# The gate product of a PEER layer as one 256-column FP32R matmul per token, with its low half copied by ScalarE

## The chip, the cores and the metric

The kernel runs on one core of one Trainium2 chip. The metric is the device time of one execution in microseconds; the number given for a kernel is the median of its runs. Besides it there is one profiled execution, from which all views of the trace come.

## The reference

The reference is a decoder trunk of two layers over 256 tokens of width 1024. Each layer has a mixer (attention, a linear recurrence and a state space branch) and then a feed-forward part called PEER. Only PEER is touched by the change:

```
x = x + peer_ffn(rms_norm(x, ffn_norm_g[l]), peer_w_q[l], peer_sub_keys[l], peer_u[l], peer_v[l])
...
s1, i1 = lax.top_k(s[..., 0, :], PEER_TOPK)        # 16 of 128 keys, first half
s2, i2 = lax.top_k(s[..., 1, :], PEER_TOPK)        # 16 of 128 keys, second half
...
eidx = jnp.take_along_axis(cidx, pos, axis=-1)     # i1 * 128 + i2, 16 experts a head, 8 heads
g = jax.nn.softmax(sc, axis=-1)
act = jax.nn.gelu(jnp.einsum('bchkd,bcd->bchk', u[eidx], hb).astype(jnp.float32))
return jnp.einsum('bchk,bchkd->bcd', (g * act).astype(hb.dtype), v[eidx])
```

There are 128 * 128 experts. Each token chooses 8 * 16 = 128 of them, each with a gate value g.

## The kernel before

All work is written out by hand per engine, with semaphores; each engine works through its own list, and nothing is scheduled by a tool.

PEER is computed densely. Instead of gathering experts, the kernel multiplies all experts with all tokens and weights the result with a dense gate matrix that is zero where a token did not choose an expert. Experts are handled in 128 units m of 128 experts. For each unit a `u_unit(m)` on TensorE multiplies the unit's 128 x 1024 weights (`xr`, loaded by DMA, split by ScalarE into `xr_hi` at L1733 and by GpSimd into `xr_lo` at L1738) with all 256 tokens: 8 tiles times three FP32R passes, 24 matmuls of 256 columns (L367 to L369). ScalarE puts Gelu over the result and writes `acts[:, m, token]`. The first 62 units (`EARLY`) run while VectorE finds the chosen experts.

Then the gate matrix is made, for `GB` = 4 tokens in a group g, 64 groups in a layer (`GT`), and in between the groups the next 62 units run, one after each group: group, unit, group, unit. This stretch is called the mixed stage below. A group takes these steps:

- VectorE makes two one-hot matrices for each of the four tokens, by comparing a row of numbers with the first and the second key index of the token's 128 choices (L2247, signals `one_hots`).
- The second one-hot is multiplied with the gate value. The gate value is split into three bf16 thirds, and so there are three weighted copies per token. VectorE makes those of two tokens (L2260), GpSimd those of one (L2141), ScalarE those of one (three instructions at L2078, function `weighted`).
- TensorE multiplies first one-hot with weighted one-hots, three accumulated bf16 matmuls of 128 columns per token, 12 in a group (L2022), into one PSUM bank. Three banks take turns (`GBANKS`), and three sets of one-hots.
- The gate values of the group have to reach `acts`. For units whose Gelu is there already, VectorE multiplies in place (L2257). For the later units ScalarE copies the gate value into `acts` (L2104), and once a later pair of units has been through Gelu (L2068, L2070), VectorE multiplies it (`gated`, L2240). These steps stand `LAG` = 3 groups behind the making of the one-hots in the lists.

After the mixed stage four more units run, and then 128 units of the second weight table are multiplied with `acts` (L2041).

In ScalarE's list the work of one step g of the mixed stage is: `x_hi` of unit 62 + g, `weighted(g)`, the copy for group g - 3, and every second step Gelu of a pair. In VectorE's list it is: one-hots of group g, the multiplication for group g - 3, weighting for group g, and every second step `gated`.

Of the kernel before, what the change touches and what calls it, by code (L numbers as in the profile page):

```python
# [28 lines left out]
BF16 = mybir.dt.bfloat16  # L29
# [48 lines left out]
for _name, _n in (("conv_w", 32), ("conv_b", 8), ("b_r", 8), ("b_i", 8), ("lam", 8),  # L78
# [23 lines left out]
XR = 4  # L102
# [3 lines left out]
EXPERT_SMALL = 4 * (2 * XR * D + 2 * 512 + 2 * 2 * GB * P + 5 * S)  # L106
# [15 lines left out]
    "gates_taken_act": 64, "gates_taken_dve": 64, "hT_high": 4, "hT_taken": 4, "h_normed": 4, "h_root": 2,  # L122
# [64 lines left out]
def trunk(nc, x_in, pos_tok, pos_row, const, wstream, small, rows, mix_row, ffn_row, subkeys, xstream, out):  # L187
    V, A, PE, PO = nc.vector, nc.scalar, nc.tensor, nc.gpsimd
    with ExitStack() as ctx:
# [6 lines left out]
        bank = [ctx.enter_context(nc.psum_tensor(f"bank{i}", [P, 512], F32)) for i in range(8)]  # L196
# [78 lines left out]
        s_gev_v, s_gev_a = sem("gates_taken_dve"), sem("gates_taken_act")  # L275
# [7 lines left out]
        def layer_programs(layer):  # L283
# [1459 lines left out]
            with ffn:  # L1743
# [4 lines left out]
                with ExitStack() as tmp:  # L1748
# [14 lines left out]
                    def ffn_scalar(act):  # L1763
# [26 lines left out]
                        for n in range(8):  # L1790
                            act.wait_ge(s_ps, past(s_ps) + n + 1)
                            A.activation(s_key[:, n // 4, 4 * (n % 4):4 * (n % 4) + 4, :],
                                         bank[6 + n % 2][:].rearrange("p (f s) -> p f s", f=4), ACT.Copy).then_inc(s_psev, 1)
# [49 lines left out]
                    def ffn_tensor(pe):  # L1843
# [30 lines left out]
                        for n in range(8):  # L1874
                            t = n // 4
                            if n >= 2:
                                pe.wait_ge(s_psev, past(s_psev) + n - 1)
                            for j in range(4):
                                hx = 4 * (n % 4) + j
                                mm = PE.matmul(bank[6 + n % 2][:, j * P:(j + 1) * P], qpT[:, hx, t * P:(t + 1) * P],  # L1880
                                               subk[:, hx, :], start=True, stop=True)
                            mm.then_inc(s_ps, 1)
# [6 lines left out]
            with ExitStack() as tmp:  # L1889
                sb("expert_pieces", [P, 2 * XR * D], F32, tmp)  # L1890
                pair_at = nc.sbuf_base
                sb("third_hot", [P, 2, 2, S], F32, tmp)
                p_hi = alias("p_hi", [P, 2, 2, S], F32R, offset=pair_at)
                hot = sb("hot", [P, 2, GB, 4, P], BF16, tmp)
                choice = sb("choice", [P, 5, S], F32, tmp)
# [23 lines left out]
                rounded = early_sb("rounded", [P], BF16)  # L1919
# [3 lines left out]
                GBANKS = 3  # L1923
                IOTA_BANK = 3
                UBANKS = 4
                LAG = 3
# [7 lines left out]
                hot3 = alias("hot3", [P, GB, 4, P], BF16, offset=pair_at)  # L1934

                def hots(g):

                    return (hot[:, 0], hot[:, 1], hot3[:])[g % 3]

                BY_DVE, BY_POOL, BY_ACT = 2, 2, 3  # L1940

                def gelu_step(q):

                    return 2 * q + 5
# [8 lines left out]

                def spread(g, c):

                    return (acts[:, c, GB * g:GB * (g + 1)],
                            bank[g % GBANKS][:].rearrange("p (s i) -> p i s", s=GB)[:, c, :])
# [26 lines left out]
                def expert_tensor(pe):  # L1984
                    def u_unit(m):

                        b = ubank(m)[:, (m % 2) * S:(m % 2 + 1) * S]
                        r = m // 2 - UBANKS
                        if r >= 0 and m % 2 == 0:
                            pe.wait_ge(s_uev, past(s_uev) + r + 1)  # L1990
                            if r >= EARLY // 2:
                                pe.wait_ge(s_gated, past(s_gated) + r - EARLY // 2 + 1)
                        if m == 4:
                            pe.wait_ge(s_psev, past(s_psev) + 8)
# [35 lines left out]
                    pe.wait_ge(s_gev_v, past(s_gev_v) + GT)  # L2030
                    pe.wait_ge(s_gev_a, past(s_gev_a) + GT)
# [22 lines left out]
                def expert_scalar(act):  # L2054
# [18 lines left out]
                    def weighted(g):  # L2073

                        act.wait_ge(s_hot, past(s_hot) + g + 1)
                        s = GB * g + BY_ACT
                        for third in range(1, 4):
                            made = A.activation(hots(g)[:, BY_ACT, third, :], hots(g)[:, BY_ACT, 3, :], ACT.Copy,  # L2078
                                                scale=choice[:, third + 1, s:s + 1])
                        made.then_inc(s_wa, 1)  # L2080

                    for m in range(EARLY):
                        if m == EARLY - 2:
                            act.wait_ge(s_gttk, past(s_gttk) + NT)
                            for h in range(3):
                                weighted(h)
# [31 lines left out]
                    act.wait_ge(s_gev_v, past(s_gev_v) + GT)  # L2118
                    act.wait_ge(s_gev_a, past(s_gev_a) + GT)
# [15 lines left out]
                def expert_gpsimd(pool):  # L2135
# [3 lines left out]
                    for g in range(GT):  # L2139
                        pool.wait_ge(s_hot, past(s_hot) + g + 1)  # L2140
                        PO.tensor_tensor(hots(g)[:, BY_POOL, 1:4, :], times(hots(g)[:, BY_POOL, 3, :], 3),  # L2141
                                         over(choice[:, 2:5, GB * g + BY_POOL], P), ALU.mult).then_inc(s_wp, 1)
# [5 lines left out]
                def expert_vector(dve):  # L2148
# [28 lines left out]
                    def chosen(t):  # L2177
# [5 lines left out]
                        for half in range(2):  # L2183
# [3 lines left out]
                            for c in range(PH // 2):  # L2187

                                place = bank[c % GBANKS][:].rearrange("p (r m) -> p r m", m=16)
# [9 lines left out]
                    thirds = bank[IOTA_BANK][:, NKEY:4 * NKEY].rearrange("p (r g j) -> p g j r", r=3, j=BY_DVE)  # L2199
# [17 lines left out]
                    for t in range(NT):  # L2217
                        dve.wait_ge(s_gt, past(s_gt) + t + 1)
                        at = slice(t * P, (t + 1) * P)
                        gate = bank[t][:, 2 * P:3 * P]  # L2220
                        dch.link(V.tensor_copy(choice[:, 0:2, at], bank[t][:, 0:2 * P].rearrange("p (j s) -> p j s", j=2)))
                        for third in range(2, 5):
                            dch.link(V.tensor_copy(rounded[:], gate))
                            dch.link(V.tensor_copy(choice[:, third, at], rounded[:]))  # L2224
                            dch.add(V.tensor_copy(thirds[:, t * P // GB:(t + 1) * P // GB, :, third - 2],
                                                  choice[:, third, at].rearrange("p (g j) -> p g j", j=GB)[:, :, 0:BY_DVE]))
                            if third < 4:
                                dch.link(V.tensor_tensor(gate, gate, choice[:, third, at], ALU.subtract))
# [4 lines left out]
                    def gated(q):  # L2233
# [4 lines left out]
                        dve.wait_ge(s_gev_a, past(s_gev_a) + spread_before(q))  # L2238
# [4 lines left out]
                    for g in range(GT + LAG):  # L2243
                        if g < GT:
                            if g >= 3:
                                dve.wait_ge(s_gates, past(s_gates) + g - 2)
                            V.tensor_tensor(hots(g)[:, :, 0:4:3, :],  # L2247
                                            iota.unsqueeze(1).unsqueeze(1).to_broadcast([P, GB, 2, NKEY]),
# [3 lines left out]
                        if g >= LAG:  # L2252

                            dve.wait_ge(s_gates, past(s_gates) + g - LAG + 1)
                            dve.wait_ge(s_uev, past(s_uev) + EARLY // 2 + multiplied(g - LAG))
                            a, b = spread(g - LAG, slice(0, EARLY + 2 * multiplied(g - LAG)))
                            V.tensor_tensor(a, a, b, ALU.mult).then_inc(s_gev_v, 1)  # L2257
                        if g < GT:
                            dve.wait_ge(s_hot, past(s_hot) + g + 1)
                            V.tensor_tensor(hots(g)[:, 0:BY_DVE, 1:4, :],  # L2260
                                            hots(g)[:, 0:BY_DVE, 3:4, :].to_broadcast([P, BY_DVE, 3, P]),
                                            thirds[:, g].unsqueeze(3).to_broadcast([P, BY_DVE, 3, P]), ALU.mult).then_inc(s_wd, 1)
# [3 lines left out]
                    dve.wait_ge(s_gev_a, past(s_gev_a) + GT)  # L2266
                    dve.wait_ge(s_gev_v, past(s_gev_v) + GT)
# [177 lines left out]
```

## Time and profile before

| | |
|---|---|
| median of 3 runs (lowest, highest) | 2507.16 us (2506.0, 2510.76) |
| the profiled execution's own time | 2510.31 us |
| its span in the trace | 2508.4 us |
| TensorE busy | 2450.2 us, 98% |
| VectorE busy | 1729.8 us, 69% |
| ScalarE busy | 1388.0 us, 55% |
| GpSimd busy | 796.9 us, 32% |
| chain that ended last | TensorE 88%, VectorE 6%, DMA 2%, ScalarE 2%, GpSimd 1% |

The span is what the trace covers. Busy times are averages over stages with different limits; what a change in the mixed stage is worth has to be read in that stage. In the trace's rows PE is TensorE, DVE is VectorE, ACT is ScalarE, POOL is GpSimd. A matmul's duration in the trace is the time until its result is there; matmuls overlap, so the time that one takes of TensorE is the distance between two starts.

### The profile page before, as it was taken

To read this page: it belongs to the slowest core of one execution; us is meant where nothing else is said; L and a number is where in the kernel's file an instruction comes from. 1 tells how busy PE (TensorE), PEld (TensorE's weight loads), DVE (VectorE), ACT (ScalarE), POOL (GpSimd) and SP (SyncE) were. 2 spreads that over 40 slices of the span, in tenths; PEclk is the share of its full clock that TensorE was granted. 3 is DMA by queue.
4 is the path that set the end of the run, shared out by engine and by line. 5 is a ranking of instruction groups with operands and counts; after the bars stand their busy time and mean duration, and the time that the engine had idled before them with its cause. 6 is when DMAs were issued, how large, how long until landed. Compare 5 with 4: busy or idle time off the path is not lost.

```text
span 2508.4 us, 45247 instructions
## 1 busy us (share of the span) xinstructions
PE 2450.2 (98%) x18518; PEld 2269.1 (90%) x18518; DVE 1729.8 (69%) x2726; ACT 1388.0 (55%) x2190; POOL 796.9 (32%) x436
## 2 busy tenths in 40 slices
PE   8999999999999999999999999999999999999999
PEld 8898899999999988888798989999999999888887
DVE  6878777499577755555678786764986778555555
ACT  5487564444566654445554965644445666544443
POOL 0011200188898830000000112002888988200000
PEclk9999999999999999999999999999999999999999
DMA  6533335355444455566555333453554444556655
GB/s 253 189 131 114 111 135 193 120 184 184 165 147 150 146 174 194 194 208 236 182 185 185 120 118 117 137 184 133 184 184 163 144 151 146 181 193 193 193 193 168
DMA packets 95963, 419.35 MB, mean 167 GB/s; under 512 B 10768, under 2 KB 11152, under 8 KB 78864
## 3 DMA queue, kind: packets, MB, share of 16 engines
q1 hardware_dynamic: 95760, 416.47, 48.6%
q8 instruction: 149, 2.44, 0.4%
q14 instruction: 54, 0.44, 0.0%
HBM read 415.38 MB, written 1.05 MB: 166 GB/s over the span
## 4 chain that ended last, share of the span: by engine, by line
PE 88%; DVE 6%; DMA 2%; ACT 2%; POOL 1%; issue 0%; SPq 0%; DVEq 0%; ACTq 0%
PE bank L2041 26%; PE bank L367 18%; PE bank L368 17%; PE bank L369 17%; PE bank L2022 3%; DMA xr<-in_xstream 1%; PE bank L763 1%; PE bank L740 1%; PE bank L724 1%; DVE ring_lo L358 1%; POOL xr_lo L1738 1%; DVE choice L2224 1%; PE bank L1880 1%; PE bank L780 1%; PE bank L859 1%; PE bank L872 1%
## 5 line engine op out<-in xcount | busy, mean ns | idle before, releaser
L1733 ACT ACTIVATE xr_hi<-xr 128x1024 fp32r<-128x1024 f32 x512 | 542.3, 1060 | 689.9 <-DMA xr<-in_xstream 686.1
L1738 POOL TENSOR_TENSOR xr_lo<-xr,xr_hi 128x1024 fp32r<-128x1024 f32 x256 | 619.8, 2425 | 409.7 <-ACT xr_hi L1733 408.6
L367 PE MATMUL bank<-featH,xr_hi 128*128 128x256 f32 x2048 | 586.6, 286 | 7.7 <-POOL xr_lo L1738 7.7
L368 PE MATMUL bank<-featL,xr_hi 128*128 128x256 f32 x2048 | 575.2, 281 | 0.0
L369 PE MATMUL bank<-featH,xr_lo 128*128 128x256 f32 x2048 | 574.8, 281 | 0.0
L1738 DVE TENSOR_TENSOR xr_lo<-xr,xr_hi 128x1024 fp32r<-128x1024 f32 x256 | 313.7, 1225 | 303.9 <-ACT xr_hi L1733 303.7
L367 PEld LDWEIGHTS bank<-featH,xr_hi 128*128 128x128 f32 x2048 | 386.0, 188 | 9.1 <-POOL xr_lo L1738 4.8
L368 PEld LDWEIGHTS bank<-featL,xr_hi 128*128 128x128 f32 x2048 | 386.4, 189 | 0.0
L369 PEld LDWEIGHTS bank<-featH,xr_lo 128*128 128x128 f32 x2048 | 385.8, 188 | 0.0
L367 PE MATMUL bank<-featH,ring_hi 128*128 128x256 f32 x1232 | 357.1, 290 | 14.9 <-DVE ring_lo L358 13.7
L368 PE MATMUL bank<-featL,ring_hi 128*128 128x256 f32 x1232 | 351.3, 285 | 0.0
L369 PE MATMUL bank<-featH,ring_lo 128*128 128x256 f32 x1232 | 350.8, 285 | 0.0
L1186 POOL TENSOR_TENSOR tok_z<-tok_z,rst 128x512 f32<-128x512 f32 (+1 forms) x32 | 51.6, 1611 | 864.1 <-DVE rst L1477 864.1
L2041 PE MATMUL bank<-xr_hi,p_hi 128*128 128x512 f32 x1024 | 316.4, 390 | 2.7 <-DVE acts_lo L2272 1.5
L2041 PE MATMUL bank<-xr_lo,p_hi 128*128 128x512 f32 x1024 | 315.3, 389 | 0.0
L2041 PE MATMUL bank<-xr_hi,acts_lo 128*128 128x512 f32 x1024 | 315.3, 389 | 0.0
L358 DVE TENSOR_TENSOR ring_lo<-ring,ring_hi 128x2048 fp32r<-128x2048 f32 x120 | 273.9, 2286 | 59.8 <-ACT ring_hi L350 58.1
L350 ACT ACTIVATE ring_hi<-ring 128x2048 fp32r<-128x2048 f32 x120 | 229.1, 1909 | 98.6 <-PE bank L369 76.5
L367 PEld LDWEIGHTS bank<-featH,ring_hi 128*128 128x128 f32 x1232 | 237.8, 193 | 23.2 <-issue 19.0
L368 PEld LDWEIGHTS bank<-featL,ring_hi 128*128 128x128 f32 x1232 | 237.8, 193 | 0.1
L369 PEld LDWEIGHTS bank<-featH,ring_lo 128*128 128x128 f32 x1232 | 237.6, 193 | 0.0
L2041 PEld LDWEIGHTS bank<-xr_hi,p_hi 128*128 128x128 f32 x1024 | 191.3, 188 | 45.7 <-DVE acts_lo L2272 3.9
(352 smaller groups left out, 4106.9 us busy)
## 6 DMA issues: line engine op xcount, KB each, us to landing
xr<-in_xstream SPq DMA_DIRECT2D x512, 512.0 KB, 3.3
ring<-in_wstream SPq DMA_DIRECT2D x128, 1024.0 KB, 4.9
smw<-in_small SPq DMA_DIRECT2D x4, 617.0 KB, 9.9
first<-in_wstream SPq DMA_DIRECT2D x4, 512.0 KB, 6.9
first<-in_wstream SPq DMA_DIRECT2D x2, 1024.0 KB, 8.3
subk<-in_subkeys SPq DMA_DIRECT2D x2, 1024.0 KB, 7.4
x<-in_x SPq DMA_DIRECT2D x2, 512.0 KB, 5.8
big<-in_mix_row SPq DMA_DIRECT2D x2, 512.0 KB, 4.8
```

Of the source, the lines that this page charges most:

```text
L350: A.activation(hi, w, ACT.Copy).then_inc(s_hi, 1)
L358: V.tensor_tensor(lo, w, hi.bitcast(F32), ALU.subtract).then_inc(s_lo, 1)
L367: PE.matmul(o, s_hi_lo[0], m_hi_lo[0], start=first, stop=False)
L368: PE.matmul(o, s_hi_lo[0], m_hi_lo[1], start=False, stop=False)
L369: return PE.matmul(o, s_hi_lo[1], m_hi_lo[0], start=False, stop=last)
L724: mm = PE.matmul(bank[2 + g][:, b * nk:(b + 1) * nk], qT[g * DH:(g + 1) * DH, i, t * P:(t + 1) * P], kT[g * DH:(g + 1) * DH, b, 0:nk], sta ...
L740: tr = PE.transpose(bank[4 + k][:, j * P:(j + 1) * P], sc[:, n % 2, j, k * P:(k + 1) * P], ident)
L1186: PO.tensor_tensor(sc[:, n % 2, :, 0:nk], sc[:, n % 2, :, 0:nk], over(rst[:, n % 2, 2, :], nk), ALU.mult).then_inc(s_scaled, 1)
L1733: A.activation(xr_hi[:, m % XR], xr[:, m % XR], ACT.Copy).then_inc(s_xhi, 1)
L1738: (PO if m < NKEY else V).tensor_tensor(xr_lo[:, m % XR], xr[:, m % XR], xr_hi[:, m % XR].bitcast(F32), ALU.subtract).then_inc(s_xlo_pool ...
L2022: mm = PE.matmul(bank[g % GBANKS][:, j * P:(j + 1) * P], hots(g)[:, j, 0, :], hots(g)[:, j, third, :], start=third == 1, stop=third == 3)
L2041: mm = PE.matmul(bank[2 * t + h][:], p, w[:, m % XR, h * 512:(h + 1) * 512], start=first_one and i == 0, stop=last and i == NKEY - 1)
```

## The change

The gate value is now split into two parts instead of three: a high half, rounded to FP32R, and a low half, the rest. The weighted one-hots of a token are two FP32R copies side by side, and the product is one matmul of 256 columns per token: columns 0 to 127 are the low half's product, columns 128 to 255 the high half's. A group fills two PSUM banks instead of one, and two pairs of banks take turns instead of three banks; the one-hots have two sets instead of three. `LAG` is 2.

The two halves now have to be added outside TensorE. ScalarE copies the low product, 128 x 512, from PSUM into a buffer `low` in SBUF. VectorE adds `low` to the high product in place in PSUM for the units that have their Gelu, adds both into `acts` for the later ones (which ScalarE's copy did before), and then multiplies as before. The Gelu results have three PSUM banks instead of four, and the key scores use other banks.

The core of the diff:

```diff
                     for g in range(GT):
-                        if g >= GBANKS:
-                            pe.wait_ge(s_gev_a, past(s_gev_a) + g - GBANKS + 1)
-                            pe.wait_ge(s_gev_v, past(s_gev_v) + g - GBANKS + 1)
+                        if g >= 2:
+                            pe.wait_ge(s_gev, past(s_gev) + g - 1)
...
                         for j in range(GB):
-                            for third in range(1, 4):
-                                mm = PE.matmul(bank[g % GBANKS][:, j * P:(j + 1) * P], hots(g)[:, j, 0, :], hots(g)[:, j, third, :],
-                                               start=third == 1, stop=third == 3)
+                            mm = PE.matmul(gate_bank(g)[:, 2 * j * P:2 * (j + 1) * P], hots(g)[:, j, 0, :], hots(g)[:, j, 1:3, :],
+                                           start=True, stop=True)
...
                     def weighted(g):
                         act.wait_ge(s_hot, past(s_hot) + g + 1)
-                        for third in range(1, 4):
-                            made = A.activation(hots(g)[:, BY_ACT, third, :], hots(g)[:, BY_ACT, 3, :], ACT.Copy,
-                                                scale=choice[:, third + 1, s:s + 1])
-                        made.then_inc(s_wa, 1)
+                        A.activation(hots(g)[:, BY_ACT, 1, :], h2.bitcast(F32), ACT.Copy, scale=choice[:, 2, s:s + 1])
+                        A.activation(h2, h2.bitcast(F32), ACT.Copy, scale=choice[:, 3, s:s + 1]).then_inc(s_wa, 1)
...
                     for g in range(GT + LAG):
                         if g >= 2 and EARLY + g < NKEY:
                             x_hi(act, EARLY + g)
-                        if 3 <= g < GT:
+                        if 2 <= g < GT:
                             weighted(g)
                         if g >= LAG:
-                            act.wait_ge(s_gev_v, past(s_gev_v) + g - LAG + 1)
-                            a, b = spread(g - LAG, slice(EARLY + 2 * multiplied(g - LAG), NKEY))
-                            A.activation(a, b, ACT.Copy).then_inc(s_gev_a, 1)
+                            n = g - LAG
+                            act.wait_ge(s_gates, past(s_gates) + n + 1)
+                            if n:
+                                act.wait_ge(s_gsum, past(s_gsum) + n)
+                            A.activation(low[:], halves(n)[:, 0], ACT.Copy).then_inc(s_glow, 1)
...
                     for g in range(GT + LAG):
                         if g < GT:
-                            if g >= 3:
-                                dve.wait_ge(s_gates, past(s_gates) + g - 2)
+                            if g >= 2:
+                                dve.wait_ge(s_gates, past(s_gates) + g - 1)
...
                         if g >= LAG:
-                            dve.wait_ge(s_gates, past(s_gates) + g - LAG + 1)
-                            dve.wait_ge(s_uev, past(s_uev) + EARLY // 2 + multiplied(g - LAG))
-                            a, b = spread(g - LAG, slice(0, EARLY + 2 * multiplied(g - LAG)))
-                            V.tensor_tensor(a, a, b, ALU.mult).then_inc(s_gev_v, 1)
+                            n = g - LAG
+                            cut_at = EARLY + 2 * multiplied(n)
+                            dve.wait_ge(s_glow, past(s_glow) + n + 1)
+                            a, small, large = spread(n, slice(0, cut_at))
+                            V.tensor_tensor(large, large, small, ALU.add)
+                            late, late_small, late_large = spread(n, slice(cut_at, NKEY))
+                            V.tensor_tensor(late, late_large, late_small, ALU.add).then_inc(s_gsum, 1)
...
+                        if g >= LAG:
+                            dve.wait_ge(s_uev, past(s_uev) + EARLY // 2 + multiplied(n))
+                            dve.wait_ge(s_gsum, past(s_gsum) + n + 1)
+                            V.tensor_tensor(a, a, large, ALU.mult).then_inc(s_gev, 1)
```

ScalarE's list in the middle of the mixed stage, before. The names are those of the section on the kernel; words in brackets are the semaphores waited for (`gates_taken_dve` is signalled by VectorE's multiplication L2257):

```order
L1733 ACTIVATE xr_hi_70<-xr_71 128x1024 [waits expert_unit_multiplied,expert_weights_loaded_3]
L2078 ACTIVATE hot<-hot,choice 128x128 [waits one_hots]
L2078 ACTIVATE hot<-hot,choice 128x128 x2
L2104 ACTIVATE acts<-bank 128x62x4 [waits gates_taken_dve]
L2068 ACTIVATE bank<-bank 128x2x28 [waits expert_unit_multiplied]
L2070 ACTIVATE acts<-bank 128x2x228
```

And the same place in the changed kernel, where lines have other numbers (L2075 and L2076 are `weighted`, L2102 is the copy of the low product, L2066 and L2068 are Gelu of a pair):

```order
L1733 ACTIVATE xr_hi_70<-xr_71 128x1024 [waits expert_unit_multiplied,expert_weights_loaded_3]
L2075 ACTIVATE hot<-hot,choice 128x128 [waits one_hots]
L2076 ACTIVATE hot<-hot,choice 128x128
L2102 ACTIVATE low<-banks 128x512 [waits gates_summed,gates_spread]
L1733 ACTIVATE xr_hi_70<-xr_71 128x1024 [waits expert_unit_multiplied,expert_weights_loaded_0]
```

The copy has stayed behind the weighting of the same step, has become longer (512 columns), and waits for TensorE's product (`gates_spread`) and VectorE's previous sum (`gates_summed`).

VectorE's list at the same place, before (L2247 one-hots, L2257 multiplication, L2260 weighting, L2240 `gated`; `hot_0_90` is the third set of one-hots):

```order
L2247 TENSOR_TENSOR hot<-bank,choice 128x4x2x128 [waits gates_spread]
L2257 TENSOR_TENSOR acts<-acts,bank 128x68x4 [waits expert_gelu,gates_spread]
L2260 TENSOR_TENSOR hot<-hot,bank 128x2x384 [waits one_hots]
L2240 TENSOR_TENSOR acts<-acts,bank 128x2x28 [waits gates_taken_act,expert_gelu]
L2247 TENSOR_TENSOR hot_0_90<-bank,choice 128x4x2x128 [waits gates_spread]
```

And in the changed kernel (L2241 one-hots, L2251 and L2253 the two additions, L2256 weighting, L2262 multiplication, L2234 `gated`; `gates_low_taken` is signalled by ScalarE's copy L2102):

```order
L2241 TENSOR_TENSOR hot<-banks,choice 128x4x2x128 [waits gates_spread]
L2251 TENSOR_TENSOR banks<-banks,low 128x70x4 [waits gates_low_taken]
L2253 TENSOR_TENSOR acts<-banks,low 128x58x4
L2256 TENSOR_TENSOR hot<-hot,banks 128x2x256 [waits one_hots]
L2262 TENSOR_TENSOR acts<-acts,banks 128x70x4 [waits gates_summed,expert_gelu]
L2234 TENSOR_TENSOR acts<-acts,banks 128x2x36 [waits gates_taken,expert_gelu]
```

Right behind the one-hots there now stands an addition that waits for ScalarE, and the weighting and the multiplication stand behind it.

## Rows read from the trace of the kernel before

**Rows 1.** Window: us; PE, PEld, DVE, ACT, POOL busy; PEclk; DMA share; GB/s.

```profile
670.35:895.86 225.51, 222.98 (x2249) 220.06 (x2248) 169.81 (x218) 150.86 (x375) 201.48 (x127) 1.00 0.43 146
```

**Rows 2.** Waits in 667 to 897 us: waiter, releaser, total us, times, longest.

```profile
ACT xr_hi L1733 <- DMA xr<-in_xstream: 72.9, 57, 3.1
DVE hot L2247 <- PE bank L2022: 30.4, 36, 2.1
...
PE bank L367 <- POOL xr_lo L1738: 2.5, 2, 1.5
```

**Rows 3.** Timeline of TensorE, one step: start us, duration us, instruction.

```profile
741.23 0.84 PE L2022 MATMUL bank<-hot 128*128 128x128 bf16 x12
741.88 0.37 PE L367 MATMUL bank<-featH,xr_hi 128*128 128x256 f32 x1
742.08 0.28 PE L368 MATMUL bank<-featL,xr_hi 128*128 128x256 f32 x1
...
744.80 0.84 PE L2022 MATMUL bank<-hot 128*128 128x128 bf16 x12
```

**Rows 4.** Timeline of TensorE: group 0, and groups 62 and 63, first layer.

```profile
670.35 0.84 PE L2022 MATMUL bank<-hot 128*128 128x128 bf16 x12
...
895.02 1.51 PE L2022 MATMUL bank<-hot 128*128 128x128 bf16 x24
```

**Rows 5.** Timeline of VectorE, one step of the mixed stage.

```profile
772.42 0.52 DVE L2257 TENSOR_TENSOR acts<-acts,bank 128x352 f32<-128x352 f32 x1 [0.43 <-ACT acts L2070]
772.86 0.95 DVE L2260 TENSOR_TENSOR hot<-hot,bank 128x768 bf16<-128x768 bf16 x1
773.73 0.37 DVE L2240 TENSOR_TENSOR acts<-acts,bank 128x216 f32<-128x216 f32 x1
774.30 1.23 DVE L2247 TENSOR_TENSOR hot<-bank,choice 128x1024 bf16<-128x1024 f32 x1 [0.20 <-PE bank L2022]
```

**Rows 6.** Timeline of ScalarE, same stretch.

```profile
771.92 0.40 ACT L2070 ACTIVATE acts<-bank 128x296 f32<-128x296 f32 x1
...
774.05 0.97 ACT L2078 ACTIVATE hot<-hot,choice 128x128 bf16<-128x128 bf16 x3
774.93 0.28 ACT L2104 ACTIVATE acts<-bank 128x160 f32<-128x160 f32 x1
```

**Rows 7.** Timelines of VectorE and ScalarE where ScalarE waits for one-hots.

```profile
671.80 1.22 DVE L2247 TENSOR_TENSOR hot<-bank,choice 128x1024 bf16<-128x1024 f32 x1
673.05 0.99 ACT L2078 ACTIVATE hot<-hot,choice 128x128 bf16<-128x128 bf16 x3 [1.14 <-DVE hot L2247]
```

**Rows 8.** Groups of VectorE in the mixed stage: count, busy us, mean ns, idle before.

```profile
L2257 DVE TENSOR_TENSOR acts<-acts,bank 128x488 f32<-128x488 f32 x2 | 1.3, 664 | 3.1 <-ACT acts L2070 2.5 <-PE bank L2022 0.6
...
L2257 DVE TENSOR_TENSOR acts<-acts,bank 128x248 f32<-128x248 f32 x3 | 1.2, 406 | 0.4 <-ACT acts L2061 0.4
...
L2257 DVE TENSOR_TENSOR acts<-acts,bank 128x248 f32<-128x248 f32 (+30 forms) x64 | 34.1, 533 | 29.2 <-ACT acts L2070 28.1 <-PE bank L2022 0.6 <-ACT acts L2061 0.4
L2240 DVE TENSOR_TENSOR acts<-acts,bank 128x24 f32<-128x24 f32 (+31 forms) x32 | 13.8, 431 | 0.0
```

**Rows 9.** Groups of the whole trace, shapes kept apart.

```profile
L2272 DVE TENSOR_TENSOR acts_lo<-acts,p_hi 128x512 fp32r<-128x512 f32 x128 | 87.5, 684 | 1.0 <-ACT p_hi L2116 1.0
...
L1042 ACT ACTIVATE tok_z<-tok_z,rst 128x128 f32<-128x128 f32 x64 | 24.9, 391 | 5.3 <-DVE rst L1470 5.2
...
L1792 ACT ACTIVATE s_key<-bank 128x512 f32<-128x512 f32 x16 | 9.6, 597 | 5.2 <-PE bank L1880 5.2
```

**Rows 10.** Groups of GpSimd in the mixed stage.

```profile
L1738 POOL TENSOR_TENSOR xr_lo<-xr,xr_hi 128x1024 fp32r<-128x1024 f32 x65 | 155.8, 2397 | 24.3 <-ACT xr_hi L1733 24.0
...
L2141 POOL TENSOR_TENSOR hot<-hot,choice 128x384 bf16<-128x384 bf16 x64 | 53.4, 835 | 2.9 <-DVE hot L2247 2.9
```

**Rows 11.** Windows around a stop of TensorE in the feed-forward's start, columns as in Rows 1.

```profile
430.00:432.00 2.00, 0.01 (x1) 0.00 (x0) 0.69 (x1) 1.94 (x6) 0.00 (x0) 1.00 0.73 184
436.00:438.00 2.00, 2.00 (x10) 2.00 (x11) 1.99 (x2) 1.77 (x1) 0.00 (x0) 0.50 0.00 0
```

More of the change, by code:

```diff
@@ L105 @@
 GB = 4
-EXPERT_SMALL = 4 * (2 * XR * D + 2 * 512 + 2 * 2 * GB * P + 5 * S)
+EXPERT_SMALL = 4 * (2 * XR * D + 2 * 3 * GB * P + 4 * S + GB * P)
 PER_LAYER = {
@@ L194, in sem @@
             return ctx.enter_context(nc.semaphore(name))
-        bank = [ctx.enter_context(nc.psum_tensor(f"bank{i}", [P, 512], F32)) for i in range(8)]
+        banks = ctx.enter_context(nc.psum_tensor("banks", [P, 8 * 512], F32))
+        bank = [banks[:, 512 * i:512 * (i + 1)] for i in range(8)]
         cst = sb("cst", [P, CONSTS])
@@ L1792, in ffn_scalar @@
                             A.activation(s_key[:, n // 4, 4 * (n % 4):4 * (n % 4) + 4, :],
-                                         bank[6 + n % 2][:].rearrange("p (f s) -> p f s", f=4), ACT.Copy).then_inc(s_psev, 1)
+                                         bank[2 + n % 2][:].rearrange("p (f s) -> p f s", f=4), ACT.Copy).then_inc(s_psev, 1)
                     def ffn_gpsimd(pool):
@@ L1879, in ffn_tensor @@
                                 hx = 4 * (n % 4) + j
-                                mm = PE.matmul(bank[6 + n % 2][:, j * P:(j + 1) * P], qpT[:, hx, t * P:(t + 1) * P],
+                                mm = PE.matmul(bank[2 + n % 2][:, j * P:(j + 1) * P], qpT[:, hx, t * P:(t + 1) * P],
                                                subk[:, hx, :], start=True, stop=True)
@@ L1890, in layer_programs @@
                 sb("expert_pieces", [P, 2 * XR * D], F32, tmp)
[L1891 to L1895, printed above, removed]
+                hot_at = nc.sbuf_base
+                hot = sb("hot", [P, 2, GB, 3, P], F32R, tmp)
+                p_hi = alias("p_hi", [P, 2, 2, S], F32R, offset=hot_at)
+                choice = sb("choice", [P, 4, S], F32, tmp)
+                low = sb("low", [P, NKEY, GB], F32, tmp)
                 acts_at = nc.sbuf_base
@@ L1918, in layer_programs @@
                 gs = early_sb("gs", [NT, 2, PH])
-                rounded = early_sb("rounded", [P], BF16)
                 GT = S // GB
[L1923 to L1926, printed above, removed]
+                IOTA_BANK = 4
+                UBANKS = 3
+                LAG = 2
                 VU = NKEY
@@ L1932, in layer_programs @@
                 LATE_FROM = LATE_PAIRS - AFTER // 2
-                hot3 = alias("hot3", [P, GB, 4, P], BF16, offset=pair_at)
+                BY_DVE, BY_POOL, BY_ACT = 2, 2, 3
                 def hots(g):
-                    return (hot[:, 0], hot[:, 1], hot3[:])[g % 3]
-                BY_DVE, BY_POOL, BY_ACT = 2, 2, 3
+                    return hot[:, g % 2]
                 def gelu_step(q):
-                    return 2 * q + 5
+                    return 2 * q + 4
                 def spread_before(q):
@@ L1952, in multiplied, with gate_bank, halves @@
                     return sum(spread_before(q) <= g for q in range(LATE_PAIRS))
+                def gate_bank(g):
+                    return banks[:, 1024 * (g % 2):1024 * (g % 2 + 1)]
+                def halves(g):
+                    return gate_bank(g).rearrange("p (s h i) -> p h i s", s=GB, h=2)
                 def spread(g, c):
-                    return (acts[:, c, GB * g:GB * (g + 1)],
-                            bank[g % GBANKS][:].rearrange("p (s i) -> p i s", s=GB)[:, c, :])
+                    return acts[:, c, GB * g:GB * (g + 1)], low[:, c, :], halves(g)[:, 1, c, :]
                 def pslot(r):
@@ L2028, in expert_tensor @@
                         u_unit(m)
-                    pe.wait_ge(s_gev_v, past(s_gev_v) + GT)
-                    pe.wait_ge(s_gev_a, past(s_gev_a) + GT)
+                    pe.wait_ge(s_gev, past(s_gev) + GT)
                     def value(i, t):
@@ L2075, in weighted @@
                         act.wait_ge(s_hot, past(s_hot) + g + 1)
-                        s = GB * g + BY_ACT
-                        for third in range(1, 4):
-                            made = A.activation(hots(g)[:, BY_ACT, third, :], hots(g)[:, BY_ACT, 3, :], ACT.Copy,
-                                                scale=choice[:, third + 1, s:s + 1])
-                        made.then_inc(s_wa, 1)
+                        h2, s = hots(g)[:, BY_ACT, 2, :], GB * g + BY_ACT
+                        A.activation(hots(g)[:, BY_ACT, 1, :], h2.bitcast(F32), ACT.Copy, scale=choice[:, 2, s:s + 1])
+                        A.activation(h2, h2.bitcast(F32), ACT.Copy, scale=choice[:, 3, s:s + 1]).then_inc(s_wa, 1)
                     for m in range(EARLY):
@@ L2084, in expert_scalar @@
                             act.wait_ge(s_gttk, past(s_gttk) + NT)
-                            for h in range(3):
+                            for h in range(2):
                                 weighted(h)
@@ L2140, in expert_gpsimd @@
                         pool.wait_ge(s_hot, past(s_hot) + g + 1)
-                        PO.tensor_tensor(hots(g)[:, BY_POOL, 1:4, :], times(hots(g)[:, BY_POOL, 3, :], 3),
-                                         over(choice[:, 2:5, GB * g + BY_POOL], P), ALU.mult).then_inc(s_wp, 1)
+                        PO.tensor_tensor(hots(g)[:, BY_POOL, 1:3, :], times(hots(g)[:, BY_POOL, 2, :].bitcast(F32), 2),
+                                         over(choice[:, 2:4, GB * g + BY_POOL], P), ALU.mult).then_inc(s_wp, 1)
                         if EARLY + g < NKEY:
@@ L2187, in chosen @@
                             for c in range(PH // 2):
-                                place = bank[c % GBANKS][:].rearrange("p (r m) -> p r m", m=16)
+                                place = bank[c % 2][:].rearrange("p (r m) -> p r m", m=16)
                                 rows = slice(2 * c * TOPK, 2 * (c + 1) * TOPK)
@@ L2198, in expert_vector @@
                     iota = bank[IOTA_BANK][:, 0:NKEY]
-                    thirds = bank[IOTA_BANK][:, NKEY:4 * NKEY].rearrange("p (r g j) -> p g j r", r=3, j=BY_DVE)
+                    gate_halves = bank[IOTA_BANK][:, NKEY:3 * NKEY].rearrange("p (h g j) -> p g j h", h=2, j=BY_DVE)
                     dve.wait_ge(s_psev, past(s_psev) + 4)
@@ L2218, in expert_vector @@
                         dve.wait_ge(s_gt, past(s_gt) + t + 1)
[L2219 to L2228, printed above, removed]
+                        at, gate = slice(t * P, (t + 1) * P), bank[t][:, 2 * P:3 * P]
+                        dch.add(V.tensor_copy(choice[:, 0:2, at], bank[t][:, 0:2 * P].rearrange("p (j s) -> p j s", j=2)))
+                        dch.link(V.tensor_copy(choice[:, 3, at].bitcast(F32R), gate))
+                        dch.link(V.tensor_tensor(choice[:, 2, at], gate, choice[:, 3, at], ALU.subtract))
+                        for h in range(2):
+                            dch.add(V.tensor_copy(gate_halves[:, t * P // GB:(t + 1) * P // GB, :, h],
+                                                  choice[:, 2 + h, at].rearrange("p (g j) -> p g j", j=GB)[:, :, 0:BY_DVE]))
                         dch.settle()
@@ L2237, in gated @@
                         dve.wait_ge(s_uev, past(s_uev) + EARLY // 2 + q + 1)
-                        dve.wait_ge(s_gev_a, past(s_gev_a) + spread_before(q))
+                        dve.wait_ge(s_gev, past(s_gev) + spread_before(q))
                         a = acts[:, m:m + 2, 0:n]
@@ L2244, in expert_vector @@
                         if g < GT:
-                            if g >= 3:
-                                dve.wait_ge(s_gates, past(s_gates) + g - 2)
-                            V.tensor_tensor(hots(g)[:, :, 0:4:3, :],
-                                            iota.unsqueeze(1).unsqueeze(1).to_broadcast([P, GB, 2, NKEY]),
+                            if g >= 2:
+                                dve.wait_ge(s_gates, past(s_gates) + g - 1)
+                            V.tensor_tensor(hots(g)[:, :, 0:3:2, :], iota.unsqueeze(1).unsqueeze(1).to_broadcast([P, GB, 2, NKEY]),
                                             choice[:, 0:2, GB * g:GB * (g + 1)].rearrange("p h s -> p s h"
@@ L2265, in expert_vector @@
                                 gated(q)
-                    dve.wait_ge(s_gev_a, past(s_gev_a) + GT)
-                    dve.wait_ge(s_gev_v, past(s_gev_v) + GT)
+                    dve.wait_ge(s_gev, past(s_gev) + GT)
                     def p_lo_pair(r):
```

16 lines of the change are left out of this document (6 added, 10 removed).

## The prediction

> **What bounds the kernel now.** The change lies in the mixed stage, so I read that stage first. Over it TensorE is busy 223.0 of 225.5 us, at full granted clock, against 169.8 for VectorE, 150.9 for ScalarE and 201.5 for GpSimd [rows 1]. The waits say the same from the other side: VectorE waits for TensorE's product, ScalarE for the expert weights, and TensorE itself waits twice, 2.5 us in all [rows 2]. TensorE sets the pace, and the others follow with some room.
>
> The step of that pace is read from TensorE's timeline: from one group's product to the next 744.80 - 741.23 = 3.57 us. Of this the twelve bf16 matmuls take 0.65 us and the 24 matmuls of the unit 2.92 us, 0.118 us each from the third start to the next group's (2.72 us for 23) [rows 3]. Group 0 starts at 670.35 and group 62 at 895.02, with group 63 right behind, some 0.65 us later [rows 4]: 225.3 us from group 0 to group 63. The second layer repeats it.
>
> The next thing to see is how VectorE and ScalarE hang together. Before, VectorE's list in a step (one-hots, multiplication, weighting, sometimes `gated`) holds no wait for ScalarE's work of the same step. It does wait for Gelu at times (28.1 us over the stage [rows 8]), and has the time for it.
>
> **What the change does to TensorE.** A group's product becomes four FP32R matmuls of 256 columns, the form of the unit's own matmuls, 4 x 0.118 = 0.47 us for 0.65. TensorE alone would then need 2.92 + 0.47 = 3.39 us a step, 0.18 less than now.
>
> **What it does to VectorE.** A step of VectorE now reads: one-hots, wait for ScalarE's copy `low`, two additions, weighting, multiplication, and in 31 of the steps `gated`. The price of each piece:
>
> - One-hots: 1.22 us [rows 5, 7]; the same 1024 columns with a wider result, as other 4-byte results cost no more per column [rows 9].
> - Two additions, together 512 columns. The multiplication of 248 columns takes 0.406 us and that of 488 takes 0.664 [rows 8], that is 1.075 ns a column and 0.14 us fixed. Two instructions: 0.28 + 0.55 = 0.83 us. Instructions without a wait between them overlap by 0.08 us (772.42 + 0.52 against a next start at 772.86, and 772.86 + 0.95 against 773.73 [rows 5]), which leaves 0.67.
> - Weighting: 512 columns instead of 768, 0.684 us by the FP32R instruction of that size [rows 9], 0.60 with the overlap.
> - Multiplication, unchanged: 0.533 mean [rows 8], 0.45.
> - `gated`, unchanged: 0.431 mean [rows 8], 0.35, in every second step, 0.18 a step.
>
> This work is 3.12 us, still under TensorE's 3.39. What decides is the wait. ScalarE's copy of group g - 2 stands in its list behind `weighted(g)`, which waits for the one-hots of group g; VectorE makes those just ahead of the addition that waits for the copy. So in every step VectorE makes one-hots, then stands until ScalarE has weighted and copied, and everything behind the addition is late by that: the weighting, the multiplication, and with it TensorE, whose next product waits for both, and then the next one-hots. The standing time:
>
> - from the one-hots' end to ScalarE's start 0.03 us (671.80 + 1.22 against 673.05 [rows 7]);
> - two weighted copies: three take 0.88 us up to the next instruction's start [rows 6], so two take 0.59; with 4-byte data 128 columns cost 0.391 us [rows 9], where the three average 0.97 less two distances of 0.29, also 0.39;
> - the copy of 512 columns out of PSUM: 0.597 us by ScalarE's other copy of that size [rows 9];
> - from ScalarE's end to VectorE's start 0.10 us (771.92 + 0.40 against 772.42 [rows 5, 6]).
>
> Together 1.32 us. A step of VectorE is then 3.12 + 1.32 = **4.44 us**, and this loop closes on itself: no number of buffers helps, since each step's piece begins where the last one's ends. It replaces TensorE's 3.39 as the pace.
>
> **The sum.** From group 0 to group 2: product and its result 0.63 us (three distances and one duration of 0.28 [rows 3]), and then one-hots to multiplication, 1.22 + 1.32 + 0.67 + 0.60 + 0.53 and handovers, 5.1 us. The other 61 steps: 61 x 4.44 = 270.8. In all 275.9 us instead of 225.3, 50.6 more in a layer, 101 in both. The last group's shorter product gives back 0.2 us a layer. The profiled execution took 2510.3 us, so 2611; its time lies 3.15 us above the median of the runs, so I forecast **2608 us** against 2507.16.
>
> **What costs nothing, and under what cover.** GpSimd weights 256 columns instead of 384 and does `xr_lo`: 0.84 + 2.40 us at most [rows 10], started when the one-hots are there; that is 3.24 us, and the unit that needs it starts 1.32 + 0.67 + 0.60 + 0.53 + 0.47 = 3.6 us after the one-hots. It has 0.35 us of room; without it each us more would be on the path. The expert weights arrive later than now only as TensorE frees their slots later, and ScalarE, which waits for them 72.9 us in the stage [rows 2], gains 0.87 us a step. The splitting of gate values ahead of the stage becomes shorter on VectorE; TensorE works on units then, and the 2.5 us that it stands at the stage's start [rows 2] lie inside the count from group 0 on. Three PSUM banks instead of four for Gelu: ScalarE has a pair's Gelu done two units before the bank is needed. After group 63 four units run, 4 x 2.9 us, which cover the last two steps of VectorE.
>
> **Bounds.** Neither an addition in place in PSUM nor a copy with this stride is in the rows. If no instruction on VectorE overlapped the next, four overlaps of 0.08 come back: 4.76 us a step, 61 x 0.32 x 2 = 39 us more, 2647. If the handovers were free and the copy cost 0.50 us (between the 160-column copy's 0.28 [rows 6] and 0.597), 4.21 us a step and 2580. I take the middle value, since the overlap stands in these very rows.
>
> The Trainium skill ("VectorE: DVE Perf Modes", Terms) says that the pipe is flushed after every VectorE instruction and the next can't issue before it is empty. By that the durations would add up without overlap and the time would be the upper bound, 2647; the rows show starts 0.08 us ahead of the previous end, so I go by the rows.
>
> **The rivals.**
> 1. *TensorE stays the bound, faster.* If VectorE didn't have to stand, its 3.12 us would hide under 3.39: (3.57 - 3.39) x 62 x 2 = 22 us less, and 5 us for the stops at the two starts, 2480. For it speaks that all engines have room. Against it: the copy would have to run ahead of `weighted` on ScalarE, and the timeline shows ScalarE's instructions strictly in the list's order [rows 6]. It decides where the standing time falls under 0.27 us. Chance 0.04. Somewhere near no change (a step of 3.61 us, half a us of standing): 0.02.
> 2. *Shorter standing.* If ScalarE's part is half as long as in the rows: 3.78 us a step, 235 us from group 0 to 63 and 2526; between there and 2580, 0.06.
> 3. *The clock falls.* TensorE would stand 1.05 us in each step. The granted clock was 1.00 through a stretch of 2 us with nothing to do, and 0.50 (1.2 GHz) in the wake of the stop that these 2 us belong to; there ten matmuls took 2 us [rows 11]. A single stop of 1.05 us is shorter than the 2 us through which it held. At 0.20 us for each of 28 matmuls a step would be 5.7 us, TensorE would be the bound again, and the time 2507 + 2 x (63 x 5.7 - 225) = 2775; it decides only where nearly half of the matmuls run at the low level, since up to there TensorE's stops absorb it. 2650 to 2775, chance 0.08. The Trainium skill ("TensorE: Matmul & The Clock Gate", A second HAM failure mode: psum-queue depth-cycling) tells of a loop whose short stops between groups of matmuls let the clock go back and forth; no such short stop in the rows did that.
>
> **How the numbers follow.** The forecast's chance is 0.80, the rivals' 0.04 + 0.02, 0.06 and 0.08. The range runs from 2580 to 2650, the two bounds; outside it lie the rivals with 0.20. A difference under 0.2% (5 us) can't be told from none here. Faster 0.04, same 0.02, slower 0.94.
>
> **What would show it.** In the changed kernel's mixed stage TensorE's distance between groups is 4.4 us, and it waits for VectorE's multiplication or weighting by about 1 us in each step. VectorE's first addition waits for ScalarE's copy by 1.3 us some 62 times a layer, and it is otherwise busy without a stop. The four matmuls of a group take 0.47 us. The granted clock stays at 1.00. Outside of the mixed stage all is as before. The prediction is wrong if the addition starts within 0.3 us of the one-hots' end, if matmuls in the stage stand 0.2 us apart, or if single additions take much over 1.1 ns a column.

## The result, and the profile after

| | before | after |
|---|---|---|
| median (lowest, highest), same chip | 2506.84 us (2506.0, 2510.76) | 2598.97 us (2596.47, 2600.97) |
| ratio, 95% interval | | 1.0364 [1.0346, 1.0382] |
| span of the profiled execution | 2508.4 us | 2594.6 us |

The changed kernel is slower by 92 us. The mixed stage is where it went. The window from the first group's product to the last, first layer, answers to [rows 1]; its columns are the stretch, its length, busy time of PE, PEld, DVE, ACT and POOL, the granted clock, DMA share and GB/s:

```profile
668.67:937.43 268.76, 221.45 (x1743) 209.42 (x1741) 190.95 (x340) 151.61 (x314) 185.82 (x126) 1.00 0.37 124
```

268.8 us instead of 225.3 from group 0 to group 63, 43.4 more in a layer and 87 in both, against 86.2 us between the two spans. No engine is busy all the time now: TensorE 82%, VectorE 71%. The granted clock was 1.00 over the stage.

The waits of the changed kernel in the stage, 668 to 940 us (waiter, releaser, total us, times, longest), answer to [rows 2]:

```profile
ACT hot L2075 <- DVE hot L2241: 116.6, 62, 2.7
...
DVE banks L2251 <- ACT low L2102: 77.1, 62, 1.2
...
PE banks L2021 <- DVE acts L2262: 47.3, 59, 3.6
DVE hot L2241 <- PE banks L2021: 11.1, 1, 11.1
```

It is a circle between VectorE and ScalarE. ScalarE waits for VectorE's one-hots in each step, and VectorE's addition waits for ScalarE's copy 62 times, 1.24 us each. TensorE hangs on the circle and is no part of it: it waits for VectorE's multiplication 59 times, and VectorE waits for TensorE once, for the first product of the stage. ScalarE's waits for DMA, 72.9 us before, have sunk to 0.4.

One turn of it is seen in VectorE's timeline, which answers to [rows 5]:

```profile
760.93 1.22 DVE L2241 TENSOR_TENSOR hot<-banks,choice 128x1024 fp32r<-128x1024 f32 x1
763.39 0.51 DVE L2251 TENSOR_TENSOR banks<-banks,low 128x328 f32<-128x328 f32 x1 [1.24 <-ACT low L2102]
763.80 0.34 DVE L2253 TENSOR_TENSOR acts<-banks,low 128x184 f32<-128x184 f32 x1
764.06 0.68 DVE L2256 TENSOR_TENSOR hot<-hot,banks 128x512 fp32r<-128x512 f32 x1
764.65 0.48 DVE L2262 TENSOR_TENSOR acts<-acts,banks 128x328 f32<-128x328 f32 x1
765.06 1.21 DVE L2241 TENSOR_TENSOR hot<-banks,choice 128x1024 fp32r<-128x1024 f32 x1
```

and in ScalarE's at the same time, which answers to [rows 6]:

```profile
762.18 0.40 ACT L2075 ACTIVATE hot<-hot,choice 128x128 fp32r<-128x128 f32 x1 [2.24 <-DVE hot L2241]
762.49 0.39 ACT L2076 ACTIVATE hot<-hot,choice 128x128 fp32r<-128x128 f32 x1
762.78 0.57 ACT L2102 ACTIVATE low<-banks 128x512 f32<-128x512 f32 x1
```

The one-hots end at 762.15. ScalarE starts weighting 0.03 us later, copies from 762.78 to 763.35, and VectorE's addition starts at 763.39. Between the two VectorE does nothing, though its weighting (L2256) needs only the one-hots.

### The profile page after: what moved, and what is told of

Its sections match the earlier page's. It is cut to its first block, busy times and chain, and to the rows that moved or that the text cites. A ratio compares the mean times of both kernels' runs of the same rounds, so it can differ in the third digit from the quotient of the medians.

```text
span 2594.6 us, 43421 instructions
## 1 busy us (share of the span) xinstructions
PE 2448.6 (94%) x17494; PEld 2251.1 (87%) x17494; DVE 1753.7 (68%) x2954; ACT 1391.9 (54%) x2062; POOL 771.0 (30%) x436
## 4 chain that ended last, share of the span: by engine, by line
PE 70%; DVE 16%; ACT 6%; issue 4%; DMA 2%; POOL 1%; SPq 0%; DVEq 0%; ACTq 0%
PE banks L2039 25%; PE banks L367 13%; PE banks L369 13%; PE banks L368 13%; DVE hot L2241 5%; DVE banks L2251 3%; DVE acts L2262 3%; ACT low L2102 2%; ACT hot L2076 2%; DMA xr<-in_xstream 1%; DVE acts L2253 1%; PE banks L763 1%; PE banks L740 1%; PE banks L724 1%; DVE ring_lo L358 1%
## 5 line engine op out<-in xcount | busy, mean ns | idle before, releaser
L367 PE MATMUL banks<-featH,xr_hi 128*128 128x256 f32 x2048 | 577.5, 282 | 1.0 <-POOL xr_lo L1738 1.0
L368 PE MATMUL banks<-featL,xr_hi 128*128 128x256 f32 x2048 | 576.7, 282 | 0.0
L369 PE MATMUL banks<-featH,xr_lo 128*128 128x256 f32 x2048 | 575.9, 281 | 0.0
L367 PEld LDWEIGHTS banks<-featH,xr_hi 128*128 128x128 f32 x2048 | 387.1, 189 | 1.8 <-POOL xr_lo L1738 0.9
L369 PEld LDWEIGHTS banks<-featH,xr_lo 128*128 128x128 f32 x2048 | 387.2, 189 | 0.0
L368 PEld LDWEIGHTS banks<-featL,xr_hi 128*128 128x128 f32 x2048 | 387.2, 189 | 0.0
L367 PE MATMUL banks<-featH,ring_hi 128*128 128x256 f32 x1232 | 357.3, 290 | 15.5 <-DVE ring_lo L358 14.4
L368 PE MATMUL banks<-featL,ring_hi 128*128 128x256 f32 x1232 | 351.2, 285 | 0.0
L369 PE MATMUL banks<-featH,ring_lo 128*128 128x256 f32 x1232 | 350.8, 285 | 0.0
L2039 PE MATMUL banks<-xr_hi,p_hi 128*128 128x512 f32 x1024 | 315.8, 390 | 2.5 <-DVE xr_lo L1738 1.7
```

The lines of the kernel that those rows point to most:

```text
L367: PE.matmul(o, s_hi_lo[0], m_hi_lo[0], start=first, stop=False)
L368: PE.matmul(o, s_hi_lo[0], m_hi_lo[1], start=False, stop=False)
L369: return PE.matmul(o, s_hi_lo[1], m_hi_lo[0], start=False, stop=last)
L2039: mm = PE.matmul(bank[2 * t + h][:], p, w[:, m % XR, h * 512:(h + 1) * 512], start=first_one and i == 0, stop=last and i == NKEY - 1)
```

## The experiments

Each is one edit to the changed kernel. Runs with an interval were timed against the kernel before on the same chip, whose median there was 2509.48 us for the first four and 2508.28 for the fifth; beside the changed kernel it was 2506.84. A difference between an experiment and the changed kernel is therefore uncertain by some 3 us.

**The copy ahead of the weighting.** ScalarE's list only:

```diff
                         if g >= 2 and EARLY + g < NKEY:
                             x_hi(act, EARLY + g)
-                        if 2 <= g < GT:
-                            weighted(g)
                         if g >= LAG:
...
                             A.activation(low[:], halves(n)[:, 0], ACT.Copy).then_inc(s_glow, 1)
+                        if 2 <= g < GT:
+                            weighted(g)
```

> The changed kernel with one edit: in ScalarE's list the copy of the low product of group g - 2 stands ahead of the weighting of group g instead of behind it. Theory (the place of the copy): VectorE no longer stands 1.24 us behind each one-hots, its step falls from 4.26 to about 3.0 us, TensorE becomes the bound again at the 3.31 us that the changed kernel's first four steps show, and group 0 to group 63 takes about 207 us instead of 268.8; 2599 - 2 x 62 = 2475 us, under the kernel before. Rival (VectorE's added work is the cost, the copy's place is not): no change, 2599. Rival (half of the standing comes back in another place): 2530 to 2550.

Measured: 2471.84 us, ratio to the kernel before 0.985 [0.9834, 0.9867]. All work is the same as in the changed kernel; some 127 us hang on the order of two entries. This version beats both kernels. Its window from the first group to the last:

```profile
669.76:876.30 206.54, 206.06 (x1743) 205.86 (x1741) 190.29 (x340) 155.54 (x310) 185.45 (x125) 1.00 0.48 159
```

206.5 us, 207 expected, and TensorE busy all through it again. In VectorE's timeline of this kernel the one-hots and the addition have no gap:

```profile
769.84 1.22 DVE L2241 TENSOR_TENSOR hot<-banks,choice 128x1024 fp32r<-128x1024 f32 x1
770.98 0.53 DVE L2251 TENSOR_TENSOR banks<-banks,low 128x360 f32<-128x360 f32 x1
```

ScalarE made the copy at 770.09, while VectorE made the one-hots. Over this stage the addition waits for the copy 10 times, 5.5 us in all, against 77.1 us in the changed kernel. The theory of the place holds, and the two rivals fall.

**The copy made twice, in its place behind the weighting.**

```diff
+                            for _ in range(1):
+                                ach.link(A.activation(low[:], halves(n)[:, 0], ACT.Copy))
                             A.activation(low[:], halves(n)[:, 0], ACT.Copy).then_inc(s_glow, 1)
```

> The changed kernel with the copy of the low product made twice in a row into the same buffer, each time for about 0.6 us with the handover. Theory (the copy lies in VectorE's loop): each of some 61 steps in a layer is 0.6 us longer, 2 x 61 x 0.6 = 73 us, 2672 us. Rival (ScalarE's idle time, 1.4 to 2.3 us a step, takes it up): 2599.

Measured: 2676.66 us, 78 us over the changed kernel. VectorE's addition waits for it by 1.88 us now instead of 1.24:

```profile
772.95 0.51 DVE L2253 TENSOR_TENSOR banks<-banks,low 128x328 f32<-128x328 f32 x1 [1.88 <-ACT low L2104]
```

So ScalarE's time at this place goes into the kernel's time one to one, although ScalarE in the changed kernel has 1.9 us with nothing to do in an average step (116.6 us in 62 waits). A copy adds 0.63 us to the standing here, not the 0.60 of the expectation, and 2 x 62 x 0.63 is the 78 us.

**The copy made twice, ahead of the weighting**, both edits together.

> Both edits: the copy ahead of the weighting, and made twice. Theory: the two copies (about 1.2 us) run beside VectorE's one-hots (1.22 us), and the standing is 0.1 us at most; VectorE's step is 3.1 us, under TensorE's 3.31, so the second copy costs nothing: 2475 to 2480 us, the same work that costs 73 us behind the weighting. ScalarE's own step is then about 3.2 us, near the bound; if it is over, some 10 to 20 us more. Rival (a copy costs its time wherever it stands): 73 us over the kernel with the copy first.

Measured: 2480.62 us, ratio 0.9884 [0.9868, 0.9901]. The second copy costs 9 us here and 78 us behind the weighting. That it isn't nothing shows in the window

```profile
669.98:880.44 210.46, 207.90 (x1743) 206.48 (x1741) 189.06 (x340) 185.59 (x373) 185.18 (x125) 1.00 0.48 158
```

which is 3.9 us longer than with one copy, and in the waits in that window:

```profile
DVE banks L2253 <- ACT low L2102: 20.6, 36, 1.4
```

The standing that was expected to be 0.1 us at most has come back in 36 of the steps, 0.57 us each. VectorE's turn is 3.38 us on average (61 turns from 670.65 to 876.81), a little over TensorE's 3.31. TensorE keeps its 3.31 until the group at 822.49; from there on every second step is 0.1 to 0.4 us longer.

**VectorE makes the copy itself.** VectorE does more, ScalarE less:

```diff
-                            A.activation(low[:], halves(n)[:, 0], ACT.Copy).then_inc(s_glow, 1)
...
+                            dve.wait_ge(s_gates, past(s_gates) + n + 1)
+                            if n:
+                                dve.wait_ge(s_gsum, past(s_gsum) + n)
+                            V.tensor_copy(low[:], halves(n)[:, 0]).then_inc(s_glow, 1)
                             dve.wait_ge(s_glow, past(s_glow) + n + 1)
```

> The changed kernel with the copy of the low product made by VectorE itself, between one-hots and addition, and not by ScalarE. VectorE's work in a step grows by 0.69 us (a copy of 512 columns out of PSUM on VectorE in this kernel), its standing behind ScalarE is gone. Theory (standing is the cost, not work): VectorE's step is 3.0 - 0.08 + 0.69 + 0.05 = 3.66 us against 4.26, group 0 to 63 is 228 us, 2517 us. Rival (VectorE's work is the cost): 0.7 us more in each step, 2599 + 85 = 2684.

Measured: 2522.52 us, ratio 1.0051 [1.0034, 1.0067]. VectorE works 228.1 us in the stage instead of 191.0, and the kernel is 76 us faster than the changed one:

```profile
668.95:899.83 230.88, 221.60 (x1743) 211.09 (x1741) 228.06 (x402) 122.22 (x251) 186.11 (x125) 1.00 0.43 144
```

VectorE is now itself the bound, 228 of 231 us, with 3.71 us a turn where 3.66 was expected (61 turns from 669.62 to 896.00). The experiment shows that 1.24 us of standing cost more than the 0.7 us of work that replaced them. It doesn't show that VectorE's work was free in the changed kernel: there 3.08 of the 4.32 us of a turn are VectorE's own work, and it lies in the circle as the standing does.

**VectorE weights in ScalarE's place.** ScalarE's `weighted` is gone, VectorE weights three tokens, GpSimd the fourth:

```diff
-                BY_DVE, BY_POOL, BY_ACT = 2, 2, 3
+                BY_DVE, BY_POOL = 3, 3
...
-                        if 2 <= g < GT:
-                            weighted(g)
```

> The changed kernel with ScalarE's weighting taken away: VectorE weights three of the four tokens (768 columns instead of 512), GpSimd the fourth. The copy of the low product keeps its length and its place in ScalarE's list, but nothing ahead of it waits for the one-hots of the same step. Theory (the wait for the one-hots ahead of the copy binds, not the copy's length): standing goes, VectorE's work is 3.0 + 0.27 = 3.27 us a step, about TensorE's 3.31; 2475 to 2490 us. Rival (VectorE's added work is the cost): 2599 + 2 x 61 x 0.27 = 2632.

Measured: 2478.63 us, ratio 0.9877 [0.986, 0.9893]. The copy has kept its length (0.58 us) and its place behind `x_hi`, and in the stage the addition waits for it 6 times, 2.3 us in all. What made it late was the entry ahead of it that waits for the one-hots of the same step. This edit takes away that entry's wait and its 0.6 us of work together; the first experiment keeps the work and moves only the order.

**The copy made four times**, behind the weighting (`range(3)` in the diff above).

> The changed kernel with the copy of the low product made four times in a row, so that TensorE stands some 2.5 to 3 us in each step instead of 0.7. Theory without the clock: a step of 4.26 + 3 x 0.6 = 6.1 us, 2599 + 2 x 61 x 1.8 = 2819 us at a granted clock of 1.00 in the mixed stage. Rival (short stops between groups of matmuls bring the clock down): the granted clock of the stage falls well under 1.00 and matmuls of the units stand 0.2 us apart; the time is then up to 2850.

Measured: 2833.55 us in a single run. Both were partly right. The clock fell, as the window of the stage shows in the third number from the end:

```profile
670.34:1056.50 386.16, 256.51 (x1743) 244.37 (x1741) 191.11 (x340) 262.56 (x498) 185.91 (x126) 0.88 0.26 86
```

TensorE's timeline in this kernel shows what became of it. After a stop of 2.75 us the unit's matmuls first stand 0.21 us apart (the level of 1.2 GHz), then 0.12 (2.4 GHz):

```profile
847.50 0.79 PE L2021 MATMUL banks<-hot 128*128 128x256 f32 x4 [2.75 <-DVE acts L2264]
848.09 0.41 PE L367 MATMUL banks<-featH,xr_hi 128*128 128x256 f32 x1
848.30 0.41 PE L368 MATMUL banks<-featL,xr_hi 128*128 128x256 f32 x1
...
851.49 0.28 PE L368 MATMUL banks<-featL,xr_hi 128*128 128x256 f32 x1
851.61 0.28 PE L369 MATMUL banks<-featH,xr_lo 128*128 128x256 f32 x1
...
853.56 0.74 PE L2021 MATMUL banks<-hot 128*128 128x256 f32 x4 [0.96 <-DVE acts L2264]
```

The slow stretch shortens the next stop to 0.96 us, and the distance to the next group remains VectorE's: 6.06 us from 847.50 to 853.56. Four steps earlier, from 822.75 to 828.80, all of the unit's matmuls stood 0.12 us apart, the stop was 2.47 us, and the distance was 6.05 us. The lower clock is paid with time in which TensorE would have stood.

The time is 14 us over the sum made without the clock, and the waits of the stage show why:

```profile
DVE banks L2253 <- ACT low L2104: 194.4, 62, 3.1
```

The standing is 3.13 us instead of 1.24, so each of the three copies added 0.63 us, as in the doubled copy, and not 0.60. 2 x 62 x 1.89 = 234 us over the changed kernel is 2833 us, which is what was measured, and VectorE waits for TensorE only at the stage's start, 11.1 us as before. The lower clock has cost nothing in the stage that can be seen.

## Why the prediction was right

The forecast was 2608 us, the range 2580 to 2650, and the measured 2598.97.

- *The wait that decides* was the right one: the addition behind ScalarE's copy, behind `weighted`, behind the one-hots of the same step. The first experiment shows it by moving the copy, the fifth by taking away the entry ahead of it, and the doubled copy by its price.
- *The standing time* was mis-sized a little: 1.32 forecast, 1.24 measured. The copy takes 0.57, not 0.60, and the handover from ScalarE to VectorE 0.04, not 0.10. The handover to ScalarE was 0.03 as forecast.
- *VectorE's pieces*, as means over 61 turns: one-hots 1.22, the two additions 0.67 and the weighting 0.60, as forecast; the multiplication 0.44 for 0.45; `gated` 0.32 for 0.35 where it stands, 0.15 a turn for 0.18.
- *The step*, 4.44 forecast: VectorE's one-hots start first in the stage at 669.35 and last at 933.00, 61 turns of 4.32 us. 0.12 us less in each of 61 turns and two layers is 14 us, and the stage is 14 us under the sum (87 for 101).
- *Some of the agreement is chance.* The forecast was too high by 9 us only, and not by 14. The medians lie 92 us apart, the two profiled executions 86: the one before is 3.5 us over the median of its runs (2510.31 against 2506.84), and the one after 2.5 us under its own (2596.47 against 2598.97).
- *The start of the stage* was read wrongly, and it cost nothing. The sum puts group 2 at 5.1 us behind group 0; it starts at 6.63 us, since two units stand between, 3.31 us a step (668.67, 671.99, 675.30, 678.62, 681.93). VectorE's loop runs from its first one-hots on all the same, and it sets the end.
- *TensorE's place.* The prediction names TensorE's product in the chain from the addition to the next one-hots; VectorE waits for it only once, at the stage's start. The sum had no term for it. The four matmuls of a group take 0.58 us where TensorE had stood (760.82 to the unit's first at 761.40), not 0.47, which TensorE's idle time covers too.
- *What was to cost nothing* did: TensorE didn't wait for GpSimd in the stage, the three Gelu banks show in no wait, and the clock of the stage was 1.00.
- *Rival 1, TensorE as the bound*, is what the reordered kernel shows, at 2472 where 2480 was worked out for it. TensorE's own gain was put at 0.18 us a step and is 0.26 (3.57 to 3.31): the slow start of a unit behind bf16 matmuls, 0.20 us from its first to its second matmul [rows 3], is gone too. 62 x 0.26 and the 2.5 us of stops at the start are 18.6 us a layer, against 225.3 - 206.5 = 18.8 measured.
- *The overlap on VectorE*, by which the forecast set the Trainium skill's flush between instructions ("VectorE: DVE Perf Modes", Terms) aside, is in the rows after: the addition at 763.39 ends at 763.90, and the next starts at 763.80.

## What to carry to other kernels

When work is handed from one engine to another and back, read both lists in order and look for an entry that waits for this step's result, with last step's finished work queued behind it. Such a circle adds up what the two engines do one after the other, while the busy shares of all engines fall. Putting the work that is ready ahead of the entry that waits opens it. Deeper buffers would not, by the argument of the prediction; no run here tried them. Another order that the lists allow, VectorE's weighting ahead of its addition, was not run. Price an added copy by what stands behind it in the lists: the same copy cost 78 us at one place and 9 us at another.

## What the runs showed of the hardware that was not expected

The granted clock fell in stretches with short, repeated stops of TensorE, though not in each of them. In the changed kernel's mixed stage, with stops of 0.3 to 1.3 us in each step, it was 1.00. A stop of 3.56 us stands ahead of the last group, and right behind it the matmuls stand 0.21 us apart (1.2 GHz) until 940.90; the window that starts with that group shows it:

```profile
937.43:941.00 3.57, 3.57 (x17) 3.57 (x18) 3.36 (x8) 1.69 (x4) 3.57 (x2) 0.52 0.02 5
```

With the copy made twice the granted clock was 0.90 in the last third of the stage (870 to 977 us). There, from 909.86 on, stops of 1.75 to 1.88 us stand ahead of every second group, and behind each of them the unit's matmuls stand 0.21 us apart at first. With the copy made four times and stops up to 3.2 us in the steps it was 0.88 over the stage; there too some units ran at 0.12 us from the start, as the one behind the stop of 2.79 us at 859.93. In [rows 11] it was 1.00 through 2 us with nothing to do, and 0.50 behind them. The Trainium skill ("TensorE: Matmul & The Clock Gate", A second HAM failure mode: psum-queue depth-cycling) describes such a back and forth in loops with short stops; the two kernels with added copies agree with it, the changed kernel's mixed stage doesn't show it. No run held the clock fixed, so what it costs where no other engine sets the pace stays open.
